# First block's FFN shift rows: from TensorE in the attention heads to VectorE, ScalarE and GpSimd in the output projection

### Which function is being tuned?

```python
def modulation(cond, w_mod, b_mod):          # w_mod[l]: 1024 x 6144, f32
    m = jax.nn.silu(cond) @ w_mod + b_mod
    return jnp.split(m[..., None, :], 6, axis=-1)

for l in range(DEPTH):                       # DEPTH = 2, D = 1024
    sh1_c, sc1_c, g1_c, sh2_c, sc2_c, g2_c = modulation(c_ctx, w_mod[l], b_mod[l])
    sh1_s, sc1_s, g1_s, sh2_s, sc2_s, g2_s = modulation(c, w_mod[l], b_mod[l])
    hp = rms_norm(xp, norm_mix[l]) * (1.0 + sc1_c) + sh1_c    # 128 context tokens
    hs = rms_norm(xs, norm_mix[l]) * (1.0 + sc1_s) + sh1_s    # 512 latent tokens
    ...                                                       # op, os_: attention @ w_o, or convolution
    xp = xp + g1_c * op
    xs = xs + g1_s * os_
    hp = rms_norm(xp, norm_ffn[l]) * (1.0 + sc2_c) + sh2_c
    hs = rms_norm(xs, norm_ffn[l]) * (1.0 + sc2_s) + sh2_s
    xp = xp + g2_c * swiglu(hp, ffn_w_gate[l], ffn_w_up[l], ffn_w_down[l])
    xs = xs + g2_s * swiglu(hs, ffn_w_gate[l], ffn_w_up[l], ffn_w_down[l])
```

### What was edited?

Chunk 3 (`sh2` of layer 0, two halves) leaves the heads and becomes the first two of now sixteen background halves. Their sixteen steps are done in the output projection, 6, 3, 3 and 4 ahead of the residual additions of its tiles 0 to 3, and their two partition sums lie inside its tiles 3 and 5. The heads keep chunks 2 and 4, in heads 0 to 3. The order is changed with it: the first gate tile waits for six scaled rows instead of one; the shift columns are made at row 5; in the last head one normalisation goes behind a low part; the sums of the background halves in the first FFN stand one place later; and in the first fast pair (`RING_AT`) ScalarE and VectorE round three blocks less ahead.

```diff
 
 COLG = 32
 GROUPS = P // COLG
-N_ROWS = 6
+N_ROWS = 4
+ROW_CHUNKS = (2, 4)
 ROW_SLOTS = 4
 RB_STEP = 0
 GLU_RB_STEP = KT - 1
...
 SHIFT_DIAGS = 12
 MIDWAY = 4
 FIRST_BG = 5
+SHIFT_CHUNK = 3
+EARLY_HALVES = 2
 LOW_BY_DMA = 2
 SUM_BY_DMA = 6
 SHIFT_TAP = 6
 CENTRE_BY_DMA = 2
 EARLY = 2
-N_HALF = 2 * (12 - FIRST_BG)
+N_HALF = EARLY_HALVES + 2 * (12 - FIRST_BG)
 BG_SLOTS = 6
-BGW_ROUND = N_HALF * KT % BG_SLOTS
+BG_AT = -EARLY_HALVES * KT % BG_SLOTS
+BGW_ROUND = (N_HALF * KT + BG_AT) % BG_SLOTS
+EARLY_STEPS = (6, 3, 3, 4)
 
 
 HOLD = 12
...
 
     if l or step < 2:
         return (None, None)
-    return {2: (0, 1), 3: (None, 2), 4: (None, 3)}.get(step, (step - 1, None))
+    return {2: (None, 2), 3: (3, 4), 4: (None, 5)}.get(step, (step + 1, None))
+
+
+def bg_chunk(j):
+
+    return SHIFT_CHUNK if j < EARLY_HALVES else FIRST_BG + (j - EARLY_HALVES) // 2
+
+
+def bg_slot(i):
+
+    return (i + BG_AT) % BG_SLOTS
 
 
 LAST_DOWN = (1, len(DOWN_K[1]) - 1)
...
         if more:
             last = [("rk", h + 1)] + [("ma", h, 1)] * rows
             o += [("v", h + 1)] + (last[::-1] if h % 2 else last)
-    o += [("wo", m) for m in range(KT)]
+    for m in range(KT):
+        o += {3: [("mh", 0)], 5: [("mh", 1)]}.get(m, []) + [("wo", m)]
 
     def ffn(l):
         r = [("stat", f"ffn{l}"), ("gate", l, 0), ("rb", f"ffn{l}"), ("gate", l, 1), ("up", l, 0), ("up", l, 1)]
...
                 if i >= ROW_SLOTS:
                     row_used(pool, i - ROW_SLOTS)
                 j, k = divmod(i, KT)
-                pool.dma_start(MODA[i % ROW_SLOTS][:], w_mod[0, k * P:(k + 1) * P, 2 * D + j * 512:2 * D + (j + 1) * 512]).then_inc(moda_landed[i % ROW_SLOTS], 16)
+                c0 = ROW_CHUNKS[j // 2] * D + j % 2 * 512
+                pool.dma_start(MODA[i % ROW_SLOTS][:], w_mod[0, k * P:(k + 1) * P, c0:c0 + 512]).then_inc(moda_landed[i % ROW_SLOTS], 16)
                 if i == ROW_SLOTS - 1:
                     move_parts(0)
                 if k == KT - 1 and j % 2 == 1:
                     move_parts(j + 1)
+            move_parts(N_ROWS + 2)
             filled(pool, ("o", HEADS - 1, 2))
             pool.wait_ge(sem("stored"), 32)
             def half_rows(i):
                 j, k = divmod(i, KT)
-                l, c0 = divmod(FIRST_BG * D + j * 512, 6 * D)
-                pool.dma_start(BGW[i % BG_SLOTS][:], w_mod[l, k * P:(k + 1) * P, c0:c0 + 512]).then_inc(bgw_landed[i % BG_SLOTS], 16)
+                l, c0 = divmod(bg_chunk(j) * D + j % 2 * 512, 6 * D)
+                pool.dma_start(BGW[bg_slot(i)][:], w_mod[l, k * P:(k + 1) * P, c0:c0 + 512]).then_inc(bgw_landed[bg_slot(i)], 16)
 
             for i in range(BG_SLOTS - 1):
                 half_rows(i)
...
                     pair([("wo", 0), ("wo", 1)], w, OH, OL, lambda k: pe.wait_ge(sem("o_split"), k + 1), done=EARLY)
                     continue
                 for j in range(2):
-                    product(("wo", m + j), w, j * P, KT, 256, OH, OL).then_inc(mm_done, 1)
+                    part = (lambda k: half_sum((m + j) // 2 - 1, k - (KT - 5))) if m + j in (3, 5) else None
+                    product(("wo", m + j), w, j * P, KT, 256, OH, OL, between=part).then_inc(mm_done, 1)
 
             def g_wait(n):
-                return lambda k: pe.wait_ge(sem("g_ready"), KT * FIRST[n] + k + 1)
+                first = 6 if n == "ffn0" else 1
+                return lambda k: pe.wait_ge(sem("g_ready"), KT * FIRST[n] + max(k + 1, first))
 
             def ffn(l):
                 n = f"ffn{l}"
...
                                                  [(HIDH[:, hs, i * HALF:(i + 1) * HALF], HIDL[:, hs, i * HALF:(i + 1) * HALF])
                                                   for i in range(2)], k == 0, k == DOWN_K[l][a] - 1)
                                     if summing and k < DOWN_K[l][a] - 1:
-                                        half_sum(step - 1, k - (DOWN_K[l][a] - 5))
+                                        half_sum(sums[0], k - (DOWN_K[l][a] - 5))
                                     if (l, a) == LAST_DOWN and m + j and k == 2:
                                         output_rows(m + j - 1)
                                 ins.then_inc(mm_done, 1)
...
                     if between is not None:
                         between(k)
 
+            def half_scale(steps):
+
+                for i in range(n_bg[0], n_bg[0] + steps):
+                    act.wait_ge(sem("bgw_first"), i + 1)
+                    w = BGW[bg_slot(i)][:]
+                    A(w, w, ACT.Copy, scale=SC[:, i % KT, 1:2]).then_inc(sem("bgw_scaled"), 1)
+                n_bg[0] += steps
+
             def gained(norm, m, l, half):
 
-                if m == 0:
+                if m == (5 if norm == "ffn0" else 0):
+                    if norm == "ffn0":
+                        was_read(act, ("mh", 1))
                     A(HH[:, :, TOK:TOK + 2], MODV[:, l, :, 24 * half:24 * half + KT].rearrange("p s k -> p k s"),
                       ACT.Copy).then_inc(sem("shift_hi"), 1)
                 for a, b, s in SEGS:
...
             for m in range(KT):
                 if m % 2 == 0:
                     round_units(U[("wo", m)] + 1)
+                if m < len(EARLY_STEPS):
+                    half_scale(EARLY_STEPS[m])
                 was_read(act, ("wo", m))
                 square("ffn0", m, X[:, m, :])
                 gained("ffn0", m, 0, 1)
...
                 dst = ACTV if kind == "gate" else TMP
                 ps1, ps2 = tile2(n1), tile2(n2)
                 late = u == RING_AT
+                lead = LEAD - (3 if late else 0)
                 if late:
-                    round_blocks(b + FAST)
+                    round_blocks(b + 5)
                 else:
                     first_copied(u)
-                    round_blocks(b + 2 + LEAD)
+                    round_blocks(b + 2 + lead)
                 copied(u, 2, dst[0][:, HALF:TOK], ps2[:, 0, 0:HALF])
-                round_blocks(b + 3 + LEAD - 3 * late)
+                round_blocks(b + 3 + lead)
                 if q >= 2:
                     act.wait_ge(sem("fast_added"), 2 * (q - 2) + 2)
                 copied(u, 3, P5[q % 2][:], ps1[:, 1, 0:HALF])
-                round_blocks(b + 4 + LEAD - 3 * late)
+                round_blocks(b + 4 + lead)
                 copied(u, 4, dst[1][:, HALF:TOK], ps2[:, 0, 0:HALF])
-                round_blocks(b + 5 + LEAD)
+                round_blocks(b + 5 + lead)
...
 
...
                     filled(dve, ("mh", j - 1))
                 dve.wait_ge(sem("bgw_first"), KT * (j + 1))
                 dve.wait_ge(sem("bgw_used"), KT * (j + 1))
-                link(V.transpose(BGTURN[:], BGACC[j % 2][:].rearrange("p s n -> p (s n)")))
-                V.tensor_reduce(out=BGSUM[:].rearrange("p s i g -> p (s i g)"), in_=BGTURN[:].rearrange("p (n c) -> p n c", c=COLG),
+                turned = (EARLYTURN if j < EARLY_HALVES else BGTURN)[:]
+                link(V.transpose(turned, BGACC[j % 2][:].rearrange("p s n -> p (s n)")))
+                V.tensor_reduce(out=BGSUM[:].rearrange("p s i g -> p (s i g)"), in_=turned.rearrange("p (n c) -> p n c", c=COLG),
                                 op=ALU.add, axis=mybir.AxisListType.X).then_inc(sem("bg_summed"), 1)
 
             def mod_half(j):
-                mod_read_chunk(("mh", j), FIRST_BG + j // 2, 4 * (j % 2), 4)
+                mod_read_chunk(("mh", j), bg_chunk(j), 4 * (j % 2), 4)
 
             def gain_low(norm, m, l, half):
 
-                if m == 0:
+                if m == (5 if norm == "ffn0" else 0):
                     dve.wait_ge(sem("shift_hi"), FIRST[norm] + 1)
                     V.tensor_tensor(HL[:, :, TOK:TOK + 2], MODV[:, l, :, 24 * half:24 * half + KT].rearrange("p s k -> p k s"),
                                     HH[:, :, TOK:TOK + 2].bitcast(F32), ALU.subtract)
...
                     else:
                         was_read(dve, ("gate", l, a + tile))
 
-                low_blocks(b + 1 + LEAD)
+                lead = LEAD - (3 if u == RING_AT else 0)
+                low_blocks(b + 1 + lead)
                 dve.wait_ge(sem("fast_used"), (FAST - 2) * q + 2)
                 dve.wait_ge(sem("fast_copied"), 4 * q + 1)
                 V.tensor_tensor(dst[0][:, left], ps1[:, 0, 0:HALF], dst[0][:, left], ALU.add).then_inc(sem("fast_added"), 1)
-                low_blocks(b + 4 + LEAD)
+                low_blocks(b + 4 + lead)
                 dve.wait_ge(sem("fast_copied"), 4 * q + 4)
                 V.tensor_tensor(dst[1][:, right], dst[1][:, right], P5[q % 2][:], ALU.add).then_inc(sem("fast_added"), 1)
-                low_blocks(b + 5 + LEAD)
+                low_blocks(b + 5 + lead)
...
 
             def apply(norm_name, l, half, midway=None):
 
...
                     if t:
                         normalise(t - 1)
                     if t == 1 and 0 <= h - 1 < N_ROWS:
-                        mod_read_chunk(("mb", h - 1), 2 + (h - 1) // 2, 4 * ((h - 1) % 2), 4)
```

(41 more changed lines are left out.)

### Where does the old version spend its time?

The page is one execution under the profiler, slowest core; times in us unless marked ns, Lnnn a source line. Parts: engine busy times, 40 slices in busy tenths (PEclk is TensorE's granted clock), DMA queues, the critical chain, the costliest instruction groups (busy, mean ns, idle before and its releaser), DMA issues.

```text
span 1567.6 us, 26496 instructions
## 1 busy us (share of the span) xinstructions
PE 1535.9 (98%) x10775; PEld 1480.8 (94%) x10775; DVE 1115.2 (71%) x1882; ACT 744.0 (47%) x1236; POOL 288.2 (18%) x344
## 2 busy tenths in 40 slices
PE   8999999999999999999999999999999999999998
PEld 6988788799999999999999999989999999999998
DVE  5657876866788746665478999987788468568453
ACT  4445555653644423442236766675465335335332
POOL 0010211000156524452353023230000000000000
PEclk9999999999999999999999999999999999999999
DMA  9332332132354544444333298875212222222322
GB/s 330 108 109 61 110 103 81 36 121 81 102 166 146 161 126 132 153 133 135 115 122 110 61 187 172 177 147 122 81 51 78 88 81 75 88 81 75 92 66 79
DMA packets 142464, 178.12 MB, mean 114 GB/s; under 512 B 13025, under 2 KB 121257, under 8 KB 141320
## 3 DMA queue, kind: packets, MB, share of 16 engines
q1 hardware_dynamic: 120128, 109.68, 22.3%
q0 software_dynamic: 21888, 66.66, 17.1%
q10 hardware_dynamic: 328, 0.10, 0.0%
HBM read 148.93 MB, written 2.79 MB: 97 GB/s over the span
## 4 chain that ended last, share of the span: by engine, by line
PE 75%; DVE 14%; DMA 4%; ACT 4%; issue 2%; SPq 1%; POOL 0%; DVEq 0%; ACTq 0%; POOLq 0%
PE PS L777 19%; PE PS L779 19%; PE PS L782 19%; DVE YACC L2874 5%; PE PS L860 5%; PE PS L858 5%; PE PS L859 5%; DMA ZACC<-ZTAP 2%; PE PS L1185 1%; DMA MODS<-in_w_mod 1%; DVE PTL L2694 1%; PE PS L1138 1%; PE PS L1196 1%; DMA Y<-YACC 1%; PE PS L1161 0%
## 5 line engine op out<-in xcount | busy, mean ns | idle before, releaser
L777 PE MATMUL PS<-HH,WH 128*128 128x320 f32 (+1 forms) x1168 | 269.7, 312 | 2.8 <-DVE HL L2298 2.2
L779 PE MATMUL PS<-HL,WH 128*128 128x320 f32 (+1 forms) x1168 | 266.1, 309 | 0.0
L782 PE MATMUL PS<-HH,WL 128*128 128x320 f32 (+1 forms) x1168 | 265.3, 308 | 0.0
L2423 DVE SCALAR_TENSOR_TENSOR X<-PS,MODV,X 128x128 f32<-128x128 f32 (+2 forms) x216 | 81.6, 434 | 183.9 <-PE PS L782 183.9
L777 PEld LDWEIGHTS PS<-HH,WH 128*128 128x128 f32 x1168 | 194.5, 188 | 7.5 <-issue 3.5
L779 PEld LDWEIGHTS PS<-HL,WH 128*128 128x128 f32 x1168 | 196.0, 188 | 0.0
L782 PEld LDWEIGHTS PS<-HH,WL 128*128 128x128 f32 x1168 | 195.8, 188 | 0.0
L2098 DVE TENSOR_TENSOR WL<-RAW,WH 128x2048 fp32r<-128x2048 f32 (+2 forms) x56 | 126.8, 2265 | 63.2 <-ACT WH L1503 62.9
L777 PE MATMUL PS<-HIDH,WH 128*128 128x320 f32 x704 | 162.5, 311 | 0.9 <-DVE HIDL L2355 0.9
L1866 ACT ACTIVATE BGW<-BGW,SC 128x512 f32<-128x512 f32 x112 | 80.8, 724 | 172.8 <-DVE BGACC L2246 122.4
L699 POOL TENSOR_TENSOR BGACC<-BGACC,BGW 128x512 f32<-128x512 f32 x97 | 132.9, 1371 | 156.6 <-ACT BGW L1866 155.5
(11 more groups left out here) (409 smaller groups left out, 3203.1 us busy)
## 6 DMA issues: line engine op xcount, KB each, us to landing
BGW<-in_w_mod POOLq DMA_DIRECT2D x112, 256.0 KB, 3.0
RAW<-in_ffn_w_gate SPq DMA_DIRECT2D x22, 1024.0 KB, 5.4
RAW<-in_ffn_w_up SPq DMA_DIRECT2D x22, 1024.0 KB, 5.4
MODA<-in_w_mod POOLq DMA_DIRECT2D x48, 256.0 KB, 3.5
RAW<-in_ffn_w_down SPq DMA_DIRECT2D x16, 768.0 KB, 4.7
RAW<-in_ffn_w_down SPq DMA_DIRECT2D x8, 1024.0 KB, 5.2
RAW<-in_conv_w_pw SPq DMA_DIRECT2D x16, 512.0 KB, 5.3
WL<-RAW POOLq DMA_DIRECT2D x8, 1024.0 KB, 9.7
```

The costliest lines, as they stand in the source:

```text
L777: mm(o, wh, xh, start=first, stop=False)
L779: mm(o, wh, xl, start=False, stop=False)
L782: ins = mm(o, wl, xh, start=False, stop=last)
L2423: ins = V.scalar_tensor_tensor(out=X[:, m, t:t + b - a], in0=tile2(n)[:, bank, a:b], scalar=g, in1=X[:, m, t:t + b - a], op0=ALU.mult, op1 ...
```

### How fast was the old version?

| | before |
|---|---|
| time, median of 3 runs | 1569.97 us (1569.83 to 1571.2) |
| profiled execution, its own time | 1570.12 us |
| its span | 1567.6 us |
| granted TensorE clock | 0.997 |
| TensorE (PE) busy | 1535.9 us (98%) |
| VectorE (DVE) busy | 1115.2 us (71%) |
| ScalarE (ACT) busy | 744.0 us (47%) |
| GpSimd (POOL) busy | 288.2 us (18%) |

### Faster or slower?

Slower: a run takes 0.9% more time than it did.

The changed kernel took 1585.57 us (median of 4 runs, 1581.99 to 1587.86) against 1570.59 us before (1569.83 to 1571.93): a ratio of 1.009, 95% interval 1.0074 to 1.0105. It is 15 us slower; 6 us faster was forecast, and the time lies outside the stated range of 1559.5 to 1569.0 us. The profiled execution has a span of 1582.9 us (before: 1567.6).

What follows compares the result with a forecast made beforehand. TensorE, busy 98% of the span, was taken to set the end. The terms -6.6 + 4 - 3 - 0.5 = -6.1 us gave 1563.9 us, range 1559.5 to 1569.0; faster 0.77, same 0.15, slower 0.08.

Steps and rivals of the forecast that it cites:

- the price in the projection: Output projection: TensorE stands 2 to 5 us at the third weight unit, 0 to 2 us at the fourth; 4 us added.
- GpSimd's pace as a small addition: Output projection: GpSimd's pace and the loads into six slots add "something" to VectorE's sixteen steps of about 1 us.
- strongest way to the other side: Output projection: engine chain at 2 us a step, not 1.4; TensorE stands 14 us; 1574 us; slower given 0.08.
- 6.6 us saved in the heads: Heads: four groups of modulation products go (1.07, 2.41, 2.02 and an assumed 1.07 us), shortening the run by 6.6 us.
- the shorter lead in layer 1: First fast pair of layer 1: rounding less ahead brings ScalarE's copies sooner, saving 3 of 5 us of TensorE's waits.
- The 0.5 us for the later sums and the moved normalisation: Later sums and moved normalisation: may save 1 us more, counted as 0.5 us.

### Why was the prediction wrong?

**The main cause: GpSimd's part of the moved work.** The forecast was 1563.9 us, and the time is 1585.6 us, 15 us more than before. The sixteen steps that form the shift row now run in the output projection through VectorE, ScalarE and GpSimd, and TensorE stands 11.6 us for the low part of the third weight unit (the rounding remainder that VectorE subtracts, without which TensorE can't start the unit) and 3.0 us for that of the fourth, where before it did not wait. With GpSimd's adds in these steps cut to 8 of 512 columns and all else kept, these waits were 1.6 and 1.0 us and the time 1572.9 us. With VectorE's multiply-adds cut instead, the time stayed at 1585.5 us, with two waits of 6.3 us. So 12.7 of the 15 us hang on GpSimd's adds. VectorE's own arithmetic, on which the forecast built its sum, costs little: without GpSimd's adds, taking it away too (with ScalarE's) brought 1.6 us more.

**The step that failed first: the price in the projection, 4 us in the sum.** The forecast held TensorE's wait for the low parts in the output projection to 4 us, taking each early step as about 1 us of VectorE's time and GpSimd's pace as a small addition (1.4 us a step). The stage grew by 18.3 us: 15.1 us of waits, 11.6 and 3.0 us for low parts and 0.5 us for a partition sum, and the rest lower clock and added products. Two things were missing.

- *The pace.* A step on GpSimd is not its add alone. It issues the next load (0.56 us), adds (1.30 us) and has 0.32 us of gaps: 2.18 us from step to step. The first half's partition sum on VectorE waits for the eighth of these steps, and the residuals and the low part stand behind it in VectorE's queue. The kernel before shows the same pace in its first FFN:

```profile
434.18 1.28 POOL L699 TENSOR_TENSOR BGACC<-BGACC,BGW 128x512 f32<-128x512 f32 x1 [5.45 <-ACT BGW L1866]
435.76 0.56 POOL L682 DMA_DIRECT2D BGW<-in_w_mod  x1 [0.30 <-POOL BGACC L699]
436.33 1.30 POOL L699 TENSOR_TENSOR BGACC<-BGACC,BGW 128x512 f32<-128x512 f32 x1
437.94 0.56 POOL L682 DMA_DIRECT2D BGW<-in_w_mod  x1 [0.30 <-POOL BGACC L699]
```

  There 2.15 us lie between the two adds. The forecast's strongest way to the other side named 2 us a step and 1574 us: the mechanism was right, its time still too low.

- *The contention.* While GpSimd adds, VectorE's instructions that read two tensors from SBUF take longer. One multiply-add of 512 columns took between 0.74 and 2.16 us in the projection, and 0.74 to 1.02 us once the adds were narrow; the low part of the third weight unit took 3.56 us against 2.28 us. The sum of squares, two residual-scaled low rows and that low part took 1.86, 2.36 and 3.56 us where 0.82, 1.01 and 2.29 us are their usual times: 3.7 us more, just ahead of TensorE's longest wait. The mean of 0.97 us in the profile of before, on which the forecast's 1 us a step rested, already mixes both kinds: the median is 0.75 us, the longest 2.19 us. The Trainium skill, "SBUF — State Buffer", section "SBUF: two separate sides", says that VectorE and GpSimd share one pair of SBUF ports, and that a VectorE instruction with two SBUF inputs and a GpSimd instruction that reads SBUF exclude each other there: the one that starts first holds the pair to its end, and the other blocks. The traces agree on the exclusion: the low part was 1.27 us longer, the GpSimd add beside it took 1.27 us, and the stretching goes when the adds are narrow. On who starts first they are less clear: the low part is recorded 0.13 us ahead of that add (365.02 and 365.15 us), and yet it is the one that grew.

The 11.6 us can be divided from the traces. With VectorE's multiply-adds narrow the wait was 6.35 us, and the first partition sum started as late as in the changed kernel (20.1 and 20.0 us behind the second unit's low part), so 6.35 us are GpSimd's pace. The other 5.3 us lie between that sum and the end of the low part: 1.6 us are VectorE's next three multiply-adds at full width (2.46 against 0.88 us), and 3.7 us the stretched instructions above.

**A cost that the sum did not have: the clock.** Behind the 11.6 us wait the granted clock was 0.50, TensorE's lower level of 1.2 GHz, until about 372.6 us, and product groups started 0.53 us apart instead of 0.29. From 368.6 us on this is an estimated 1.7 us. The Trainium skill, "TensorE: Matmul & The Clock Gate", section "What's actually happening", names 1.2 GHz as the state of an idle TensorE; the trace agrees.

**The second step that failed: 6.6 us saved in the heads.** The forecast took TensorE's time in the four groups of modulation products as saved in full. The products were gone (the fourth group had taken the 1.07 us that were assumed), and the heads took 225.9 us against 226.7. In head 4 the saving was real (27.4 us before, 24.9 us after the change). Between heads 5 and 6 the products had covered TensorE's wait for the roots of the keys' squares, which VectorE delivers at its own time: without them TensorE waits 2.18 and 0.59 us there, the granted clock falls to 0.50 behind the waits, and head 6 took 26.4 us in the changed kernel's trace and 27.5 us in three others without the products, instead of 25.4 us. Four such products put back at this one place, results unused, kept the clock at 1.00, and the heads of that one execution were 2.5 us shorter than without them (223.7 against 226.2 us, same chip). In the kernel's whole time this did not show (1584.7 against 1584.2 and 1585.6 us). The rows of before showed TensorE busy there because of the very work that was to go; they could not show what it hid. That the clock, and not the wait alone, makes up the loss is read from head 6: the wait lies ahead of it, and still it is 1 to 2 us longer. Heads 0 to 3 lost a little too: they took 123.2 us against 121.4 before, 1.6 us of it in head 0, which ran longer at the lower clock (granted clock 0.74 and 0.50 in the two stretches from 108 to 116 us, against 0.58 and 0.99). In four other traces with the changed heads they took 121.8 to 122.1 us; the cause of the difference to before is not shown.

**What was right: the shorter lead in layer 1.** With ScalarE and VectorE rounding three blocks less ahead in the first fast pair, 3 us were forecast as saved; made alone, this gave 2.2 us (0.8 to 3.8). Its waits fell from 5.0 to 3.4 us in the changed kernel, that is by 1.6 us and not by 3; where the rest of the gain comes from is not shown.

**The 0.5 us for the later sums and the moved normalisation** can't be told apart. The wait for the background sum in the first FFN grew from 1.1 to 2.0 us, and the wait for the last head's first low part fell from 1.1 to 0.6 us.

**The parts together.** With the arithmetic of the early steps cut to 8 columns on all three engines the changed kernel takes 1571.2 us, as much as before (ratio 1.000, 0.9987 to 1.0013): the lead gives 2 to 3 us and the heads next to nothing, while the projection still takes 4.9 us more, with a wait of 2.4 us for the fourth unit's low part, a lower clock behind it, and two partition sums. Placing the low parts ahead of the early steps did not help: 1584.2 us, since the partition sum and the release of its PSUM tile, which stand in the same queue, then blocked TensorE for 4.0 and 9.2 us. That order also made VectorE wait 3.5 us for ScalarE's rounding and GpSimd 3.3 us for its next scaled row, so the sum itself came 3.5 us later.

What stays open: pace and contention are divided by reading single traces; no run changed one and kept the other, for instance by issuing the loads from another queue. And it is not shown why the heads ahead of head 4 are no faster than before.

### What carries over to other kernels?

When work moves to a chain of engines, take the step time of its slowest member from a timeline, start to start, with the issue of its loads, and not from the mean of one instruction; then ask what stands behind the join in the queue of the engine that feeds TensorE. VectorE's idle time is no room for a step that waits for GpSimd in the middle. And before taking work from a TensorE that is 98% busy, ask of each piece what arrives while it runs: where the next operand comes later than the piece ends, the piece costs nothing, and its absence can cost the clock.

### What did the runs show of the hardware?

- With GpSimd's 512-column f32 adds running, VectorE's multiply-add of 512 columns took up to 2.16 us (0.74 us alone) and its 2048-column subtraction 3.56 us (2.29 us). In the other direction, with the early steps of all three engines cut to 8 columns, an 8-column add on GpSimd took 0.21 us as a rule and up to 2.9 us beside VectorE's two-input instructions (it ran from 352.44 us to 355.37 us, and VectorE's 2048-column subtraction from 353.03 us to 355.32 us).
- Two waits of TensorE between heads 5 and 6, of 2.2 and 0.6 us, were followed by a lower clock in all five traces that have them: 0.55 and 0.59 over the next 8 us with the early steps cut to 8 columns, 0.93 and 0.65 in the changed kernel. With four more products ahead of the first wait, which then was 1.1 us, the clock stayed at 1.00, and the heads were shorter with more work in them (223.7 against 226.2 us, one execution each).
